# Six gate units of the state-space scan by seven products of quarters, in one chain with the eight later gate units

## The diff under test

The z units 2 to 7 become units by seven products, with tokens on the partitions, in one chain (`in2`) with the eight later gate units. The chain has one set of mixes, sums and one place for the copied first product; mixes and sums move to an area that two early expert weights held, so these two loads are issued later, at the seventh unit of `w_ssd_out2` in place of the first of `w_z2`. The four mixes move ahead of the scan. VectorE joins each z unit between the norm of the group before and the y of this one, and ScalarE copies, waits for the join and applies Silu.

```diff
--- before
+++ after
@@ -426,20 +426,19 @@
 
         KH = KD // 2
         SEVEN_UP = list(range(2, KF))
-        SEVEN_GATES2 = [4, 5, 6, 7, 0, 1, 2, 3]
+        SEVEN_IN2 = ([("w_z2", i) for i in range(2, 8)] + [("w_gates2", i) for i in (4, 5, 6, 7, 0, 1, 2, 3)])
+        in2 = lambda w_name, i: SEVEN_IN2.index((w_name, i))
         SEVEN_IN1 = ([("w_qkv", i) for i in (4, 5, 6, 7, 0, 1, 2, 3)] + [("w_gates", i) for i in (8, 9, 10, 11)]
                      + [("w_qkv", i) for i in (8, 9, 10, 11)] + [("w_gates", i) for i in range(8)])
         in1 = lambda w_name, i: SEVEN_IN1.index((w_name, i))
         block4 = lambda ap: ap.rearrange("p (k n) -> p k n", k=KH)
-        gates2_sums = [[block4(sq[:, 512 * n:512 * n + 512]) for n in (1, 2, 3)]]
-        gates2_mix = [block4(scratch[:, 1024:1536]), block4(scratch[:, 1536:2048]), hT[:, 0:KH, P:SEQ],
-                      block4(scratch[:, 2560:3072])]
         SEVEN_ATT2 = [1, 2, 3, 4, 5]
         att_mix = [block4(spare[:, 512 * n:512 * n + 512]) for n in range(4)]
         att_sums = [[block4(spare[:, SLOT + 512 * n:SLOT + 512 * n + 512]) for n in range(3)]]
         unused = CON_AT["level"][0]
         assert FIRST * P >= 512
-        gates2_kept = [con_sb[:, unused:unused + 512].rearrange("p (a n) -> p a n", a=4)]
+        in2_mix, in2_sums = att_mix, att_sums
+        in2_kept = [con_sb[:, unused:unused + 512].rearrange("p (a n) -> p a n", a=4)]
 
         def seven_unit(w_name, i):
 
@@ -1159,6 +1158,10 @@
                 lo = (h % 2) * A_DIM
                 return [(qT2[lo:lo + A_DIM, h // 2, qs], kT2[lo:lo + A_DIM, h // 4, ks])]
 
+            def seven_in2(w_name, i):
+
+                seven("in2", None, SEVEN_IN2, in2(w_name, i), hT, in2_mix, in2_sums, by_token=(w_name == "w_z2"))
+
             def fill_xbc(h):
                 if h < A_HEADS:
                     to_features(("xbc", h // 2), "w_xbc2", hT)
@@ -1193,19 +1196,15 @@
                     m = nc.tensor.transpose(b[:, p * P:(p + 1) * P], cv[:, n % 2, p * P:(p + 1) * P], ident)
                 m.then_inc(product_ready, 1)
 
-            def seven_gates(n):
-
-                seven("gates2", "w_gates2", SEVEN_GATES2, n, hT, gates2_mix, gates2_sums)
-
             def fill_ssd(n):
                 if n < 2:
-                    to_tokens(("z", 2 * n + 2), "w_z2", hT)
-                    to_tokens(("z", 2 * n + 3), "w_z2", hT)
+                    seven_in2("w_z2", 2 * n + 2)
+                    seven_in2("w_z2", 2 * n + 3)
                 elif n < 4:
-                    to_tokens(("z", n + 4), "w_z2", hT)
+                    seven_in2("w_z2", n + 4)
                 elif n < 6:
-                    seven_gates(2 * n - 8)
-                    seven_gates(2 * n - 7)
+                    seven_in2("w_gates2", 2 * n - 4)
+                    seven_in2("w_gates2", 2 * n - 3)
                 else:
                     if n == 6:
                         for h in range(A_HEADS // 2):
@@ -1255,11 +1254,11 @@
                     b = new("yo", g)
                     pe.wait_ge(bank_free("yo", g), used("yo", g) - 1)
                     mm(b[:, :], xbcT[:, 20 + g, P:SEQ], state[:, g, :], start=True, stop=True).then_inc(product_ready, 1)
-            seven_gates(4)
-            seven_gates(5)
+            seven_in2("w_gates2", 0)
+            seven_in2("w_gates2", 1)
             turn_y(7)
-            seven_gates(6)
-            seven_gates(7)
+            seven_in2("w_gates2", 2)
+            seven_in2("w_gates2", 3)
             for n in range(8):
                 pe.wait_ge(bank_free("ynt", n), used("ynt", n))
             def seven_ssd(p):
...
@@ -1580,6 +1579,8 @@
             for u, (name, i, n) in enumerate(UNITS):
                 if u in (first_ssd + 4, first_ssd + 5, first_ssd + 6):
                     early_experts(2 + 2 * (u - first_ssd - 4), 4 + 2 * (u - first_ssd - 4))
+                if u == first_ssd + 6:
+                    early_experts(0, 2)
                 if 0 <= u - RING - first_down < 16:
                     p, b = divmod(u - RING - first_down, 4)
                     if b == 0:
@@ -1600,8 +1601,6 @@
                                  row_buf[0:PROB, :].rearrange("p (r i) -> p r i", r=2)).then_inc(S("rows_out"), 16)
                 if u == UNITS.index(("w_o_mla", 0, 2048)) + RING:
                     invert_blocks()
-                if u == UNITS.index(("w_z2", 0, 2048)):
-                    early_experts(0, 2)
                 first = half if u == 0 else 0
                 sp.dma_start(ring[u % RING][:, first:n], A[name][i][:, first:n]).then_inc(landed[u % RING], 16)
                 if u == 0:
@@ -1736,8 +1735,8 @@
                 for n in range(4):
                     down_sums(p, n)
             weight_sums("att2", "w_att2", SEVEN_ATT2, att_sums)
-            pool.wait_ge(product_ready, made("xt", 0, 3))
-            weight_sums("gates2", "w_gates2", SEVEN_GATES2, gates2_sums)
+            pool.wait_ge(product_ready, made("att2", SEVEN_ATT2[-1], "b"))
+            weight_sums("in2", None, SEVEN_IN2, in2_sums)
 
             def ssd_sums(p, n):
 
...
@@ -2170,9 +2169,16 @@
             attention("swa", A_HEADS, swa_out, True, sc2, PT2, fill_xbc)
 
             def z_gated(i):
-                act.wait_ge(product_ready, made("z", i))
-                A_(zs[:, :, i * 256:(i + 1) * 256], at("z", i)[:, :].rearrange("p (t n) -> p t n", t=TT),
-                   ACT.Silu).then_inc(bank_free("z", i), 1)
+                if i < 2:
+                    act.wait_ge(product_ready, made("z", i))
+                    A_(zs[:, :, i * 256:(i + 1) * 256], at("z", i)[:, :].rearrange("p (t n) -> p t n", t=TT),
+                       ACT.Silu).then_inc(bank_free("z", i), 1)
+                    return
+                n, key = in2("w_z2", i), ("in2", ("w_z2", i), "b")
+                kept("in2", SEVEN_IN2, n, in2_kept)
+                act.wait_ge(S("in2_joined"), n + 1)
+                A_(zs[:, :, i * 256:(i + 1) * 256].rearrange("p t (j n) -> p j t n", j=2),
+                   at(*key)[:, :].rearrange("p (j t n) -> p j t n", j=2, t=TT), ACT.Silu).then_inc(bank_free(*key), 1)
 
             def xs_kept(c, j):
                 act.wait_ge(product_ready, made("xt", c, j))
...
@@ -2960,6 +2966,9 @@
                     dve.wait_ge(S("att_gate_ready"), 1)
                 mul(gA[:, pair, :], gA[:, pair, :], quads(at(("o_swa", i))[:, :], 2)).then_inc(bank_free("o_swa", i), 1)
 
+            first_mixes("in2", hT, in2_mix)
+            last_mixes("in2", hT, in2_mix)
+
             def mask_rows(n):
                 dve.wait_ge(S(f"rows_landed{n % 4}"), 16 * (n // 4 + 1))
                 add(quads(decay2[:, n % 4, :]), quads(decay2[:, n % 4, :]), rep(con("neg_late"), 4, P))\
@@ -2984,6 +2993,14 @@
                 dve.wait_ge(product_ready, made("ynt", n))
                 mul(ysT[:, g * 4:g * 4 + 4, c * P:(c + 1) * P], quads(at(("ynt", n))[:, :]),
                                       b3(col("ssd_norm", g * 4, 4), 4, P)).then_inc(bank_free("ynt", n), 1)
+
+            def in2_upper(w_name, i):
+
+                uppers("in2", SEVEN_IN2, in2(w_name, i), in2_kept)
+
+            def in2_joined(w_name, i):
+
+                joined("in2", SEVEN_IN2, in2(w_name, i), in2_kept)
 
             mask_rows(0)
             mask_rows(1)
@@ -3008,15 +3025,14 @@
                     mask_rows(2 * n + 3)
                 if n >= 1:
                     y_norm(n - 1)
-                if n == 1:
-                    first_mixes("gates2", hT, gates2_mix)
-                if n == 3:
-                    dve.wait_ge(product_ready, made("z", 7))
-                    last_mixes("gates2", hT, gates2_mix)
+                if n < 4:
+                    for i in ((2 * n + 2, 2 * n + 3) if n < 2 else (n + 4,)):
+                        in2_upper("w_z2", i)
+                        in2_joined("w_z2", i)
                 if n in (4, 5):
-                    for g_ in (2 * n - 8, 2 * n - 7):
-                        uppers("gates2", SEVEN_GATES2, g_, gates2_kept)
-                        joined("gates2", SEVEN_GATES2, g_, gates2_kept)
+                    for i in (2 * n - 4, 2 * n - 3):
+                        in2_upper("w_gates2", i)
+                        in2_joined("w_gates2", i)
                 if n >= 2:
                     dve.wait_ge(product_ready, made("ynt", n - 2))
                 y = cv[:, n % 2, :]
@@ -3033,8 +3049,9 @@
                     add(y, y, tmp[:, 0, :]).then_inc(S("dve_step"), 1)
                     dve.wait_ge(S("dve_step"), nth("dve_step"))
                 if c == 0:
-                    dve.wait_ge(bank_free("z", 2 * n), used("z", 2 * n))
-                    dve.wait_ge(bank_free("z", 2 * n + 1), used("z", 2 * n + 1))
+                    for i in (2 * n, 2 * n + 1):
+                        key = ("z", i) if i < 2 else ("in2", ("w_z2", i), "b")
+                        dve.wait_ge(bank_free(*key), used(*key))
                 mul(y, y, zs[:, c, part]).then_inc(S("yz"), 1)
```

(38 more changed lines are left out.)

## The program it belongs to

```python
def ssd_branch(z, xbc, dt_raw, conv_w, conv_b, dt_bias, a_log, d_skip, ssd_norm_g):
    ...
    cb = jnp.einsum('bclgn,bcsgn->bclsg', cm, bm)
    y_diag = jnp.einsum('bclsgj,bcsgjp->bclgjp', cb[..., None] * decay, xdt)
    ...
    states = jnp.einsum('bclgn,bclgjp->bcgjpn', bm, xdt * decay_to_end[..., None])
    ...
    y_off = jnp.einsum('bclgn,bcgjpn->bclgjp', cm, prev) * jnp.exp(a_cum)[..., None].astype(xs.dtype)
    y = (y_diag + y_off + xs * d_skip.reshape(G, J)[:, :, None].astype(xs.dtype)).reshape(b, s, SSD_D_INNER)
    yz = (y * jax.nn.silu(z)).reshape(b, s, G, SSD_D_INNER // G)
    return rms_norm(yz, ssd_norm_g.reshape(G, -1)).reshape(b, s, SSD_D_INNER)
```

## The kernel as it stood

| | |
|---|---|
| median of 3 runs | 1428.74 us |
| profiled execution | 1430.44 us, span 1428.7 us |
| granted clock, mean | 0.99 |
| busy share of the span | PE 96%, VectorE 51%, ScalarE 23%, GpSimd 28% |
| chain that ended last, by engine | PE 77%, DMA 14%, VectorE 4%, issue 2% |
| chain, by line | 619 (quarters) 20%, 540 (plain units) 15%, 554 (by token, z among them) 5% |

### Profiler output for the unedited kernel

One profiled execution on the slowest core, in us unless ns is written; L12 is line 12 of the kernel. 1 busy time (PEld: TensorE's weight loads), 2 busy tenths in 40 slices (PEclk: granted clock), 3 DMA queues, 4 the chain that ended last, 5 costly groups with the idle time before them and its releaser, 6 DMA issues.

```text
span 1428.7 us, 27382 instructions
## 1 busy us (share of the span) xinstructions
PE 1367.1 (96%) x11366; PEld 1153.2 (81%) x11366; DVE 732.1 (51%) x1665; ACT 324.9 (23%) x732; POOL 401.8 (28%) x318
## 2 busy tenths in 40 slices
PE   9999999999999999999999999999999997888768
PEld 8978999998899999998888999998666664554535
DVE  3838675341588895668844664544323322222212
ACT  1153311330111101112555631102111111111101
POOL 1516651530388887330001233830000000000000
PEclk9999999999999999999999999999999999999989
DMA  8443424234454435444433444667999999999996
GB/s 343 152 173 135 184 96 163 90 113 153 148 174 157 144 131 215 155 159 167 170 121 138 144 167 177 262 242 299 428 431 430 429 431 431 431 430 432 428 427 281
DMA packets 46138, 349.37 MB, mean 245 GB/s; under 512 B 11096, under 2 KB 12216, under 8 KB 20416
## 3 DMA queue, kind: packets, MB, share of 16 engines
q1 hardware_dynamic: 42704, 339.12, 60.1%
q10 hardware_dynamic: 2960, 6.40, 1.3%
q0 software_dynamic: 352, 2.11, 0.4%
HBM read 396.43 MB, written 1.51 MB: 279 GB/s over the span
## 4 chain that ended last, share of the span: by engine, by line
PE 77%; DMA 14%; DVE 4%; issue 2%; ACT 1%; POOL 1%; SPq 0%; ACTq 0%; DVEq 0%; POOLq 0%
PE bank L619 20%; PE bank L540 15%; DMA ring<-w_up_e_dram 14%; PE bank L1435 7%; PE bank L1079 5%; PE bank L554 4%; PE bank L1277 3%; PE bank L1458 3%; PE bank L1483 3%; PE bank L1469 2%; PE bank L667 2%; PE bank L806 1%; PE bank L762 1%; PE bank L607 1%; PE bank L1242 1%
## 5 line engine op out<-in xcount | busy, mean ns | idle before, releaser
L2330 DVE TENSOR_TENSOR xT<-xT,bank 128x512 f32<-128x512 f32 (+2 forms) x102 | 64.8, 641 | 226.3 <-PE bank L1458 181.9
L540 PE MATMUL bank<-work,ring 128*128 128x256 f32 x704 | 153.6, 379 | 0.0
L540 PEld LDWEIGHTS bank<-work,ring 128*128 128x128 f32 x704 | 133.4, 190 | 18.8 <-issue 1.0
L1667 POOL TENSOR_TENSOR work<-ring 128x512 f32<-128x512 f32 x45 | 58.2, 1293 | 246.0 <-PE bank L619 104.7
L619 PE MATMUL bank<-hT,ring 128*128 128x128 f32 x832 | 103.4, 276 | 1.3 <-DVE work L2321 1.2
L619 PEld LDWEIGHTS bank<-hT,ring 128*128 128x128 f32 x832 | 98.0, 192 | 6.5 <-issue 4.4
L1435 PE MATMUL bank<-ring,work 128*32 128x256 f32 x928 | 78.1, 399 | 18.8 <-DMA ring<-w_up_e_dram 7.7
L619 PE MATMUL bank<-work 128*128 128x128 f32 x760 | 93.1, 275 | 0.1
L1435 PE MATMUL bank<-work 128*32 128x256 f32 x960 | 76.5, 393 | 16.9 <-DMA work<-w_up_e_dram 8.0
L619 PEld LDWEIGHTS bank<-work 128*128 128x128 f32 x760 | 88.9, 192 | 0.2 <-POOL work L1669 0.2
L540 PE MATMUL bank<-hT,ring 128*128 128x256 f32 x384 | 85.0, 380 | 1.3 <-DVE work L2321 1.3
(11 more groups left out here) (448 smaller groups left out, 2775.3 us busy)
## 6 DMA issues: line engine op xcount, KB each, us to landing
work<-w_down_e_dram SPq DMA_DIRECT2D x16, 3072.0 KB, 39.2
work<-w_gate_e_dram SPq DMA_DIRECT2D x9, 3072.0 KB, 36.2
work<-w_up_e_dram SPq DMA_DIRECT2D x9, 3072.0 KB, 39.3
ring<-w_gate_e_dram SPq DMA_DIRECT2D x8, 3072.0 KB, 40.0
ring<-w_up_dram SPq DMA_DIRECT2D x22, 1024.0 KB, 4.8
ring<-w_up_e_dram SPq DMA_DIRECT2D x7, 3072.0 KB, 40.1
ring<-w_gates_dram SPq DMA_DIRECT2D x20, 1024.0 KB, 4.9
ring<-w_qkv_dram SPq DMA_DIRECT2D x12, 1024.0 KB, 4.8
```

The costliest lines, as they stand in the source:

```text
L540: m = mm(b[:, j * SEQ:(j + 1) * SEQ], w[:, k, j * P:(j + 1) * P], tile(k), start=(k == 0), stop=(k == kt - 1))
L1667: nc.gpsimd.tensor_tensor(s[0], w["A21"], w["A22"], ALU.add).then_inc(S(name + "_summed"), 1)
L2330: return v.tensor_tensor(dst, a, b, ALU.add)
```

## Timing with the edit

The kernel now needs 0.61% more time.

The changed kernel takes 1439.44 us, median of 5 runs (1434.33 to 1440.53), against 1428.92 us (1428.43 to 1431.18) in the same measurement: ratio 1.0061, 95% interval 1.005 to 1.0072. It is slower by 10.5 us by the medians and by 8.7 us by the ratio; 1439.44 us lies above the range given.

What follows compares the result with a forecast made beforehand. TensorE was taken to set the time around the scan: 4.2 us saved, less 1.6, less 1.6 to 3, between 1 us gained and 0.4 us lost. Forecast 1428.4 us, from 1426.2 to 1431.2; within 0.2% had 0.76.

Steps and rivals of the forecast that it cites:

- The saving: Gate units on TensorE: a unit by sevens saves about 0.7 us, six save 4.2 us at most.
- The wait for the first bank: First new z unit: TensorE stands some 1.6 us until ScalarE has copied the first turned block of x.
- The longer loop: Groups 2 and 3: copy and join put y's add at about 797, TensorE 1 to 2 us earlier: wait 1.6 us.
- The sums beside VectorE: Groups 2 and 3: GpSimd's sums slow the norm's product from 0.48 to 1.50 us, so the wait may be 3 us.
- The strongest way to the other side: Groups 1 to 3: sums delay VectorE operations 1 us each, a stall per group, about 1432 us; slower had chance 0.14.
- groups 4 and 5 absorb the rest: Scan groups 4 and 5: their longer fills should absorb the remaining waits; no further time was put on them.
- the moved expert loads: The two expert loads move to a stretch where the queues have room, and cost nothing.

## Afterwards

### Why the prediction was wrong

The main cause: GpSimd's weight sums now run beside the scan's chain on VectorE, lengthen its operations there, and TensorE has to wait for y's norm and then runs at the low clock. In a trace of the changed kernel TensorE stood 6.38 us in group 3 of the scan (groups are counted from 0). With the sums cut to 4 columns for every unit whose sums fall into groups 0 to 3 it stood 1.68 us there, and the kernel took 1431.86 us, 3.2 us more than the kernel before in that measurement and not 10.5 us more; with VectorE's joins cut to 8 columns as well it took 1427.30 us, 1.4 us less than the kernel before (1428.69 us).

- **The saving**, put at 0.7 us a unit and 4.2 us in all, was right in kind: 6.26 us by sevens against 6.91 us, 3.9 us for six.
- **The wait for the first bank**, put at 1.6 us, was 1.58 us in the two traces of the changed kernel, and in that of every variant that put nothing in its place. The clock stayed at 1.00 behind it.
- **The longer loop** of copy, join and Silu, put at a wait of 1.6 us, was 1.68 us in group 3 once the sums were away. Counted from the scan's first z product, y's add in group 2 then came 1.1 us later than before (1.8 was forecast), and TensorE was at its next turn 1.9 us earlier (1 to 2 was forecast). That the joins are its cause is shown by the run that cut them too: 0.16 us.
- **The sums beside VectorE** are the term that was mis-sized, and the step that failed. The prediction took one slow row (1.50 against 0.48 us) and added 1.4 us to the wait, which made it 3 us at most; it was 3.38 and 6.38 us in the two traces of the changed kernel. In the trace with 6.38 us four operations stand in the chain beside sums, and are 1.07, 1.05, 1.02 and 1.05 us longer: 4.2 us. In the one with 3.38 us the mask's two additions and the norm's product are, together 3.2 us. They meet because each unit's sums wait for products of the unit before, so that a z unit's or gate unit's sums run beside every group. In the kernel before, the first later gate unit's sums were done by 768 us, at the end of group 0, and none followed until 811 us; now they come at 798 us in one trace and at 806 us in the other. With the z units' own sums cut alone the wait was 5.92 us, beside the sums of that gate unit (1436.53 us).
- **The clock** was no term of the sum, though a wait of up to 3 us was. In two traces of the changed kernel (1434.33 and 1438.47 us), TensorE stood 3.38 and 6.38 us, and the granted clock was 0.50 in the 7 us behind. In the second, 9.44 us went by for 4.87 us of work: 4.57 us. With the wait in group 2 filled by products whose results nobody uses, the turn, y and the state behind it took 3.10 us at a clock of 1.00, not 6.02 us; with the wait in group 3 filled so, and the z units' sums cut, they took 3.14 us, not 6.02. The first of these kernels was no faster for it (1440.85 us), as a wait of 5.98 us came in group 3; the second took 1434.08 us with the products and 1436.53 us without, measured apart, with intervals that overlap.
- **The strongest way to the other side**, several VectorE operations 1 us later each, a stall in each group and 1432 us (above the upper end of its own range, 1431.2), named the engines rightly but not the form: one long wait, and the clock behind it.
- **That groups 4 and 5 absorb the rest** held in the traces of the changed kernel, which show no such wait in them. For the moved expert loads no wait shows in the scan.

The sum in the terms of the trace of 1438.47 us: 3.9 saved, 1.58 for the bank, 6.38 for the wait, 4.57 for the clock, so 8.6 us lost; from the first z product to the first product of w_ssd_out2 that trace has 156.99 us (748.72 to 905.71) against 147.26, 9.7 us more. 1.1 us, spread in tenths over the groups, was not traced.

Which group has the wait differs between the two traces, and their timelines lead back to which of two operations starts first in group 1. There the mask's two additions start when their rows have landed. In the trace of 1434.33 us they start at 771.25 us, 0.08 us behind the first of a unit's sums, and take 3.43 us; in the trace of 1438.47 us at 770.86 us, 0.07 us ahead of it, and take 2.37 us. In this one VectorE then reaches group 2's mask at 787.03 us, ahead of the next sums (788.17), no wait follows, and the sums after those meet group 3. In the other, group 2's mask meets the sums, the wait holds the z unit 7 back, and the sums behind it start at 805.78 us, when group 3's norm (804.18) is through. So the wait in group 2 spared group 3: with it filled by products, a wait in group 3 was there as well. This is read from the timelines, and no run set the order on purpose; why the rows land at different times stays open.

On the ports the trace follows a rule of the Trainium skill. Its page "SBUF — State Buffer", section "Who interferes with whom", says that a VectorE instruction with two SBUF inputs contends with a GpSimd instruction that reads SBUF, and that one with at most one SBUF input, outside the modes that use both port pairs, does not. The trace agrees for the products of two SBUF tensors, which took 1.7 us beside sums and 0.69 us without, and for three join additions that read a PSUM bank, which took 1.01 us both ways. The copy of one SBUF tensor took 1.22 us beside sums and 0.17 us without; no run here shows in which mode it ran.

On the clock, "TensorE: Matmul & The Clock Gate", section "What's actually happening", in the Trainium skill says that "the default state is throttled, and activity releases the throttle". The traces agree as to the order: behind 6.38 us of TensorE's standing the granted clock was 0.50 for 9.44 us of work, and 0.98 in the 2.4 us after that.

### What to carry to other kernels

Where a change trades products on TensorE for sums on GpSimd, look up in the timeline which VectorE operations with only SBUF inputs will run beside those sums, and add the lengthening once for each of them in the chain, not once for all; look as well at when each unit's sums will run once the chain is joined (here those of the first later gate unit moved from 763 us, in group 0, to 798 us in one trace, beside group 3's chain). A wait of TensorE is to be priced with the stretch behind it: here 6.38 us of standing brought 4.57 us of low clock. The smaller count of products paid only in the kernel that left out most of the sums and joins (1427.30 against 1428.69 us); no run here kept the sums whole and moved them away from the chain.

### What the runs showed of the hardware that was not expected

- A wait of 1.68 us ahead of the turn was followed by the low clock (y and the state 2.42 and 2.02 us, against 1.90 and 1.08), while the wait of 1.58 us for the first bank was not, in any trace that has it.
- A copy of 128x4 elements, 0.17 us alone, took 1.22 us beside a GpSimd sum: it was lengthened by about as much (1.05 us) as a product of 128x512 elements (1.07 us).
- GpSimd's own operations beside VectorE's took 1.59 to 1.81 us at times, against 1.27 us: both sides lose.
